# Hybrid decoder step on one core: prompt attention by units of four heads, with V as the stationary operand

## The chip, the core and the metric

One core of a Trainium2 chip runs the whole program as one launch. The metric is device time in microseconds (us). Engines are named as in the profile: PE is TensorE (PEld its weight loads), DVE is VectorE, ACT is ScalarE, POOL is GpSimd, SP is SyncE.

## The reference

One inference step of a two-layer decoder over 512 prompt rows and 8 x 8 sample rows. Layer 0 is SwiGLU, a pooling and gMLP mixer, SwiGLU. Layer 1 is SwiGLU, sparse attention with three branches, SwiGLU. The change touches the prompt's attention alone. There every query sees all keys of the selected and the window branch up to itself (512 rows fit both), so both are plain causal attention with keys and values of their own. Beside them stands a branch over 31 compressed blocks:

```python
s_c = einsum('btghd,bngd->bghtn', q, kc) * scale - slopes * dist_c
p_cmp = masked_softmax(s_c, dist_c >= 0);  o_cmp = einsum('bghtn,bngd->btghd', p_cmp, vc)
# selected (r = 0) and window (r = 1): per head, over keys 0..t
s = einsum('bqghd,bkgd->bghqk', q, k_r) * scale - slopes * dd
o_r = einsum('bghqk,bkgd->bqghd', masked_softmax(s, dd >= 0), v_r)
o = gates[0] * o_cmp + gates[1] * o_slc + gates[2] * o_win;  y = o @ w_out
```

There are 16 query heads in 4 groups, each with 64 dims, and 4 key/value heads.

## The kernel before

The program writes out each engine's queue by hand; the order between engines is set by semaphores alone. Stages follow each other: FFN and mixer of layer 0, FFN and projections of layer 1, the compressed blocks of the prompt, the prompt attention, a pipelined decode loop over eight sample sequences, output projection and FFN.

The prompt attention (L1366 to L1433 on VectorE, L969 to L988 on ScalarE, L1986 to L2039 on TensorE) walks through `UNITS`: for each query tile i (128 rows, i = 0 to 3) one unit "cmp", all 16 heads of the compressed branch at once, then 32 units "full", one per branch r, group pair gp, head h and group g2. A full unit is one head over (i+1) x 128 keys. Its way through the engines:

- `prompt_soft` (L1385): one VectorE instruction adds the distances and takes the row maximum (with a second instruction for its accumulator read), L1387 multiplies the maximum by the slope.
- `prompt_exp` (L940): ScalarE's exponential, in SBUF, with the row sum as accumulator.
- `prompt_transposes` (L2008): P is turned in blocks of 128 x 128 on TensorE into bank 4 or 5; `pt_copy` (L949) on ScalarE brings it back to SBUF.
- the output matmuls (L2030): the turned P is the stationary operand (128 columns), 64 columns of V stream, one matmul a key block.
- `prompt_out` (L1413 to L1419): reciprocal of the sum, times the gate, then scaled and added onto `otok`, rows by tokens.

At the end of a tile, eight transposes (L1961) turn `otok` into the layout of the output projection, and ScalarE and VectorE copy them into `qT` (L917, L1314). The cmp unit has 8 score matmuls (L1993), five VectorE instructions in a row (L1374 to L1381), one exponential over 512 columns (L938), its own reciprocal and gate (L1394 to L1397), four transposes and four matmuls of 256 columns (L2026). TensorE's loop issues, in unit n's turn, the scores of unit n+2, the transposes of n+1 and the outputs of n.

Around it: SyncE's first window and new-V loads for the decode loop (L591 to L596) wait for counts that the prompt units raise; GpSimd's gather of the second key block waits for the tile-end transposes (`pool.wait_ge(t_ready, R0)`). The decode loop counts on the same semaphores, so it carries `NU`, the number of prompt units, as an offset.

Of the kernel before, what the change touches and what calls it, by code (L numbers as in the profile page):

```python
# [11 lines left out]
ALU = mybir.AluOpType  # L12
# [3 lines left out]
P = 128  # L16
# [129 lines left out]
def bass_hybrid_trunk_step(nc, a, consts, cdram, outs):  # L146
# [6 lines left out]
    with ctx:  # L153
# [189 lines left out]
        otok = ptile.rearrange("p (i n) -> p i n", i=2)  # L343
# [58 lines left out]
        t_act = sem("t_act")  # L402
        t_dve = sem("t_dve")
# [25 lines left out]
        def units():  # L429

            out = []
            for i in range(TT):
                out.append(("cmp", i, 0, 0, 0, 0))
                out += [("full", i, r, gp, h, g2) for r in range(2) for gp in range(2) for h in range(HPG) for g2 in range(2)]
            return out
        UNITS = units()
        NU = len(UNITS)

# [13 lines left out]
        def key_slot_read(s, c):  # L454

            return NU + (s * SU + (1 if c == 3 else c + 1) if c >= 3 else (s - 1) * SU + c + 10)
        R0 = 2 * TT
# [4 lines left out]
        assert NU % 6 == 0 and R0 % 2 == 0  # L462
# [11 lines left out]
        def _(sp):  # L474
# [113 lines left out]
            with sp.Fori(0, DB) as b:  # L588
                sp.wait_ge(o_ready, b * SU + (NU - SU + 10))
                apart(sp)  # L590
                sp.dma_start(key_slots[0], cache_win[bass.ds(b, 1)].rearrange("o (p j) k g d -> (o p) (j k g d)", j=4))\  # L591
                    .then_inc(win_full, 16)
                sp.wait_ge(o_done, b * SU + NU)
                sp.dma_start(vnew[0:DT, 0, :], slc_s[bass.ds(b, 1), :, 1].rearrange("o t g d -> (o t) (g d)")).then_inc(vn_full, 16)
                sp.dma_start(vnew[0:DT, 1, :], win_s[bass.ds(b, 1), WIN - DT:WIN, 1].rearrange("o t g d -> (o t) (g d)"))\
                    .then_inc(vn_full, 16)  # L596
# [19 lines left out]
        def _(pool):  # L616
# [129 lines left out]
            pool.wait_ge(t_ready, R0)  # L746
# [25 lines left out]
        def _(act):  # L772
# [141 lines left out]
            def t_round(n, dst, src):  # L914

                act.wait_ge(t_ready, n + 1)
                act.activation(dst, src, ACT.Copy).then_inc(t_act, 1)  # L917

# [50 lines left out]
            def prompt_exp(n):  # L969
                kind, i, r, gp, h, g2 = UNITS[n]  # L970
                sl = slope((2 * gp + g2) * HPG + h)
                if kind == "cmp":
                    exps(n, n % 3, 512, None, None, None)
                else:
                    exps(n, n % 3, (i + 1) * P, sl, ps_nb[:, n % 16:n % 16 + 1], ps_l[:, n % 16:n % 16 + 1])

            prompt_exp(0)
            pt_copy(0, 0, P, 512, bank(4))
            prompt_exp(1)
            for n, (kind, i, r, gp, h, g2) in enumerate(UNITS):  # L980
                if n + 1 < NU:
                    pt_copy(n + 1, (n + 1) % 2, P, 512 if UNITS[n + 1][0] == "cmp" else (UNITS[n + 1][1] + 1) * P,
                            bank(4 + (n + 1) % 2))
                if n + 2 < NU:
                    prompt_exp(n + 2)
                if i > 0 and kind == "cmp" or n + 1 == NU:
                    i0 = i if n + 1 == NU else i - 1
                    t_round(2 * i0, qT[:, 0:4, i0 * P:(i0 + 1) * P], bank(0).rearrange("p (h t) -> p h t", h=HPG))  # L988
# [38 lines left out]
            def k_round(b, o, a):  # L1027
                c = CHUNK[a]
                for gp in range(2):
                    n = b * SR + (o * SR + R0 + 2 * c + gp)  # L1030
                    act.wait_ge(t_ready, n + 1)
                    act.activation(kTc[:, gp, :], bank(gp), ACT.Copy).then_inc(k_act, 1)

            def exp_unit(b, o, a):
                exps(b * SU + (o * SU + NU + a), a % 3, unit_width(a), sl, a_["nb"][:, a:a + 1],
                     a_["ls"][:, COL[a]:COL[a] + 1])

            def copy_unit(b, o, a):
                w = unit_width(a)
                n = b * SU + (o * SU + NU + a)  # L1040
# [65 lines left out]
        def _(dve):  # L1106
# [204 lines left out]
            def t_round(n, dst, src):  # L1311

                dve.wait_ge(t_ready, n + 1)
                return dve.tensor_copy(dst, src).then_inc(t_dve, 1)  # L1314

# [49 lines left out]
            def prompt_soft(n):  # L1365
                kind, i, r, gp, h, g2 = UNITS[n]  # L1366
                dve.wait_ge(sc_ready, n + 1)
                if n >= 3:
                    dve.wait_ge(ptp_ready, n - 2)
                S = sp3[:, n % 3, :]  # L1370
                if kind == "cmp":
                    S3 = S.rearrange("p (u n) -> p u n", u=NH)

                    step(dve.tensor_tensor(S3, bank(2 + n % 2).rearrange("p (u n) -> p u n", u=NH),  # L1374
# [6 lines left out]
                    dve.tensor_tensor(S3, S3, bc(C("uslope")), ALU.mult).then_inc(soft, 1)  # L1381
                    return
                c = n % 16
                w = (i + 1) * P
                step(dve.tensor_tensor_reduce(out=S[:, 0:w], in0=bank(2 + n % 2, w), in1=C("negd")[:, TP - w:TP], scale=1.0,  # L1385
                                              scalar=-3e38, op0=ALU.add, op1=ALU.max, accum_out=ps_mx[:, c:c + 1]))
                dve.tensor_scalar(ps_nb[:, c:c + 1], ps_mx[:, c:c + 1], -slope((2 * gp + g2) * HPG + h), None,  # L1387
                                  ALU.mult).then_inc(soft, 1)

            def prompt_cmp_scale(n):  # L1390

                kind, i, r, gp, h, g2 = UNITS[n]
                dve.wait_ge(p_ready, n + 1)
                step(dve.tensor_reduce(a_["cl"], sp3[:, n % 3, :].rearrange("p (u n) -> p u n", u=NH), AX.X, ALU.add))  # L1394
# [3 lines left out]
                                       a_["cl"].rearrange("p (a h g) -> p a h g", a=2, h=HPG),  # L1398
                                       gates[:, i, 0:NH].rearrange("p (a g h) -> p a h g", a=2, g=2), ALU.mult))

            def prompt_out(n):
                kind, i, r, gp, h, g2 = UNITS[n]
                O = otok[:, i % 2, :]
                if kind == "cmp":
                    dve.wait_ge(o_ready, n + 1)
                    dve.tensor_tensor(O.rearrange("p (u d) -> p u d", u=NH),
                                      psum[:, 6 * 512:8 * 512].rearrange("p (u d) -> p u d", u=NH),
                                      a_["cl"].rearrange("p (u o) -> p u o", o=1).broadcast_to([P, NH, HD]), ALU.mult)\
                        .then_inc(o_done, 1)
                    return  # L1410
                c = n % 16
                dve.wait_ge(p_ready, n + 1)
                step(dve.reciprocal(ps_cf[:, c:c + 1], ps_l[:, c:c + 1]))  # L1413
                gc = (1 + r) * NH + (2 * gp + g2) * HPG + h
                step(dve.tensor_tensor(ps_cf[:, c:c + 1], ps_cf[:, c:c + 1], gates[:, i, gc:gc + 1], ALU.mult))
                dve.wait_ge(o_ready, n + 1)
                dve.wait_ge(o_done, n)
                u = (gp * HPG + h) * 2 + g2
# [828 lines left out]
```

## Time and profile before

| what | us |
|---|---|
| median of 3 runs | 3353.66 (3350.31 to 3354.91) |
| the profiled execution | 3353.04 |
| its span, first to last instruction | 3351.2 |
| PE busy in the span | 3167.2 (95%) |
| PEld busy | 2899.1 (87%) |
| DVE busy | 1309.3 (39%) |
| ACT busy | 1008.5 (30%) |
| POOL busy | 923.0 (28%) |
| the chain that ended last, share on PE | 79% |
| mean granted clock of TensorE | 0.951 |

Most of the span is dense f32 matmul work of the projections (L1677). The prompt attention runs from about 1800 to 2081 us of the span. The granted clock is a share of 2.4 GHz: 0.50 is 1.2 GHz. Busy time of PE counts a matmul until its modelled end, so neighbouring matmuls overlap in it; the distance between two starts says how long one keeps the engine.

### The profile page before, as it was taken

To read this page: it belongs to the slowest core of one execution; us is meant where nothing else is said; L and a number is where in the kernel's file an instruction comes from. 1 tells how busy PE (TensorE), PEld (TensorE's weight loads), DVE (VectorE), ACT (ScalarE), POOL (GpSimd) and SP (SyncE) were. 2 spreads that over 40 slices of the span, in tenths; PEclk is the share of its full clock that TensorE was granted. 3 is DMA by queue.
4 is the path that set the end of the run, shared out by engine and by line. 5 is a ranking of instruction groups with operands and counts; after the bars stand their busy time and mean duration, and the time that the engine had idled before them with its cause. 6 is when DMAs were issued, how large, how long until landed. Compare 5 with 4: busy or idle time off the path is not lost.

```text
span 3351.2 us, 56430 instructions
## 1 busy us (share of the span) xinstructions
PE 3167.2 (95%) x23752; PEld 2899.1 (87%) x23752; DVE 1309.3 (39%) x2867; ACT 1008.5 (30%) x1658; POOL 923.0 (28%) x403
## 2 busy tenths in 40 slices
PE   6999999989999899998999999999999997899997
PEld 6999977789999899998997666978788775799997
DVE  3111334232023411134004665877777762311124
ACT  2111210131121311123112444555555552321122
POOL 2333330053333433434412000111111110333432
PEclk9999999989999899998995799999999989899998
DMA  7233221122323223223342000455555562223320
GB/s 146 68 89 82 66 83 58 53 82 63 95 72 86 64 72 91 76 68 74 82 152 64 1 1 26 176 203 205 200 213 215 214 190 88 69 71 93 82 61 34
DMA packets 365911, 329.36 MB, mean 98 GB/s; under 512 B 60469, under 2 KB 345397, under 8 KB 347920
## 3 DMA queue, kind: packets, MB, share of 16 engines
q1 hardware_dynamic: 322264, 180.59, 19.3%
q0 software_dynamic: 21216, 139.89, 11.8%
q10 hardware_dynamic: 22240, 6.17, 0.9%
q8 instruction: 140, 2.29, 0.3%
q14 instruction: 51, 0.42, 0.0%
HBM read 320.39 MB, written 14.58 MB: 100 GB/s over the span
## 4 chain that ended last, share of the span: by engine, by line
PE 79%; DVE 9%; issue 6%; DMA 3%; POOL 2%; ACT 1%; DVEq 0%; POOLq 0%; ACTq 0%
PE psum L1677 53%; PE psum L1997 3%; PE psum L1908 3%; PE psum L1941 3%; PE psum L1943 2%; PE psum L1942 2%; PE psum L2030 2%; PE psum L2008 2%; PE psum L2106 2%; DMA big<-in_cache_l_slc_kv,idx 2%; POOL w_sp L626 1%; DVE w_room L1448 1%; DVE ch_lo L1319 1%; PE psum L2087 1%; DVE x_lo L1186 1%
## 5 line engine op out<-in xcount | busy, mean ns | idle before, releaser
L1677 PE MATMUL psum<-x_hi,w_sp 128*128 128x288 f32 x5888 | 1041.5, 299 | 40.2 <-DVE x_lo L1186 24.4
L626 POOL TENSOR_TENSOR w_sp<-ring,w_sp 128x2048 fp32r<-128x2048 f32 (+2 forms) x162 | 680.2, 4199 | 1291.2 <-ACT w_sp L786 1291.1
L1677 PEld LDWEIGHTS psum<-x_hi,w_sp 128*128 128x128 f32 x5888 | 879.6, 191 | 44.7 <-issue 23.6
L1677 PE MATMUL psum<-x_lo,w_sp 128*128 128x288 f32 x2944 | 637.4, 298 | 0.0
L1677 PE MATMUL psum<-h_hi,w_sp 128*128 128x288 f32 (+1 forms) x2816 | 502.0, 298 | 0.0
L1677 PEld LDWEIGHTS psum<-x_lo,w_sp 128*128 128x128 f32 x2944 | 480.9, 191 | 0.0
L1677 PEld LDWEIGHTS psum<-h_hi,w_sp 128*128 128x128 f32 (+1 forms) x2816 | 416.7, 189 | 10.5 <-issue 9.9
L786 ACT ACTIVATE w_sp<-ring 128x2048 fp32r<-128x2048 f32 (+1 forms) x162 | 275.7, 1702 | 445.2 <-PE psum L1677 406.6
L1162 DVE TENSOR_TENSOR h_hi<-act_tmp,psum 128x576 f32 (+1 forms) x88 | 66.4, 754 | 861.4 <-ACT act_tmp L825 861.4
L1941 PE MATMUL psum<-ch_hi,w_hi 128*128 128x256 f32 (+1 forms) x1056 | 322.2, 305 | 5.9 <-issue 3.2
L825 ACT ACTIVATE act_tmp<-psum 128x576 f32<-128x576 f32 x88 | 57.4, 652 | 853.3 <-PE psum L1677 853.3
L1943 PE MATMUL psum<-ch_hi,w_lo 128*128 128x256 f32 (+1 forms) x1056 | 303.5, 287 | 0.0
L1942 PE MATMUL psum<-ch_lo,w_hi 128*128 128x256 f32 (+1 forms) x1056 | 303.5, 287 | 0.0
L1677 PE MATMUL psum<-h_lo,w_sp 128*128 128x288 f32 (+1 forms) x1408 | 301.5, 296 | 0.0
L1125 DVE SCALAR_TENSOR_TENSOR yT<-yT,psum 128x576 f32<-128x576 f32 (+1 forms) x80 | 60.3, 754 | 492.0 <-PE psum L1677 492.0
L1941 PEld LDWEIGHTS psum<-ch_hi,w_hi 128*128 128x128 f32 x1056 | 206.9, 196 | 23.7 <-issue 8.9
L1677 PEld LDWEIGHTS psum<-h_lo,w_sp 128*128 128x128 f32 (+1 forms) x1408 | 226.5, 189 | 0.0
L922 ACT ACTIVATE ch_hi<-w_room 128x512 fp32r<-128x512 f32 (+1 forms) x264 | 163.6, 621 | 154.5 <-DVE w_room L1448 134.4
L1942 PEld LDWEIGHTS psum<-ch_lo,w_hi 128*128 128x128 f32 x1056 | 207.3, 196 | 0.2
L1943 PEld LDWEIGHTS psum<-ch_hi,w_lo 128*128 128x128 f32 x1056 | 207.0, 196 | 0.0
L1448 DVE STREAM_TRANSPOSE w_room<-ring 128x512 f32<-128x512 f32 x256 | 180.3, 705 | 10.8 <-PE psum L1943 4.2
L1319 DVE TENSOR_TENSOR ch_lo<-w_room,ch_hi 128x512 fp32r<-128x512 f32 (+1 forms) x264 | 175.5, 666 | 3.3 <-ACT ch_hi L922 3.3
(270 smaller groups left out, 3696.3 us busy)
## 6 DMA issues: line engine op xcount, KB each, us to landing
ring<-in_w_ffn_in SPq DMA_DIRECT2D x168, 512.0 KB
ring<-in_w_ffn_out SPq DMA_DIRECT2D x32, 640.0 KB
ring<-in_w_ffn_out SPq DMA_DIRECT2D x32, 384.0 KB
ring<-in_w_ffn_out SPq DMA_DIRECT2D x32, 320.0 KB
extras<-in_cache_l_win_kv SPq DMA_DIRECT2D x8, 1024.0 KB, 6.7
out<-in_cache_l_win_kv SPq DMA_DIRECT2D x1, 8064.0 KB
ring<-in_w_in_even SPq DMA_DIRECT2D x6, 1024.0 KB
ring<-in_w_in_odd SPq DMA_DIRECT2D x6, 1024.0 KB
```

What stands on the lines that cost most here:

```text
L626: pool.tensor_tensor(w_sp[:, u % 2, 1, 0:w], ring[:, slot, 0:w], w_sp[:, u % 2, 0, 0:w].bitcast(F32), ALU.subtract).then_inc(lo_ready, 1)
L786: act.activation(w_sp[:, U % 2, 0, 0:w], ring[:, slot, 0:w], ACT.Copy).then_inc(hi_ready, 1)
L922: act.activation(ch_hi[:, u, :, 0:n], ch_raw[:, u, :, 0:n], ACT.Copy).then_inc(ch_high, 1)
L1319: dve.tensor_tensor(ch_lo[:, u, :, 0:n], ch_raw[:, u, :, 0:n], ch_hi[:, u, :, 0:n].bitcast(F32), ALU.subtract)\
L1448: dve.transpose(ch_raw[:, pl].rearrange("p k (t c) -> p t k c", t=2), chunk_pairs[G % 2][:, :, c0:c0 + 256].rearrange("p t (k c) -> p t k ...
L1677: last = pe.matmul(out[:, c], lhsT, rhs[:, c * TH:(c + 1) * TH], start=start, stop=stop)
L1908: last = pe.matmul(psum[:, o0 * 512 + i * 256:o0 * 512 + (i + 1) * 256], xs[:, k, t0:t0 + P], ws[:, k, :], start=k == 0 and j == 0, stop=k ...
L1941: pe.matmul(out, w1_hi[:, v, r, 2 * pl + dh, :], hi, start=pl + dh + r == 0, stop=False)
L1942: pe.matmul(out, w1_hi[:, v, r, 2 * pl + dh, :], lo, start=False, stop=False)
L1943: last = pe.matmul(out, w1_lo[:, v, r, 2 * pl + dh, :], hi, start=False, stop=pl + dh + r == 5)
L1997: last = pe.matmul(bank(2 + n % 2, (i + 1) * P), qT[rows, gp * HPG + h, i * P:(i + 1) * P], kT[rows, r, gp, 0:(i + 1) * P], start=True, st ...
L2008: last = pe.transpose(bank(4 + n % 2)[:, j * P:(j + 1) * P], sp3[:, n % 3, j * P:(j + 1) * P], ident)
```

## The change

The prompt attention is ordered anew; the arithmetic is the same.

- A full unit is now four heads: two pairs p = 0, 1, each with both groups g2 of a pair gp (`prompt_units`). Per gp and head pair hp the order is full (r = 0), cmp, full (r = 1); there are 32 full units and 16 cmp units. The compressed scores, maximum and exponential are still made once a tile, with the first cmp unit; a cmp unit is one transpose and four small matmuls.
- Scores of a pair: two matmuls one behind the other on the two row halves, into banks 2p and 2p+1.
- The maximum (`prompt_max`) multiplies by the slope inside the same instruction.
- After the exponential VectorE scales P itself by gate / sum (`prompt_coef`), in SBUF.
- A key block of four heads is a step: four transposes into one bank (4 or 5 in turns), one copy of 512 columns (even steps by ScalarE, odd ones by VectorE, `prompt_copy`), two products with V as the stationary operand (64 columns) and 256 columns of turned P streaming, into the lower and the upper 64 partitions.
- All branches and key blocks add up in PSUM banks 6 and 7, already in the layout of the output projection; `otok`, its additions and the tile-end transposes go.
- P of the full units lies in three rooms of 2048 columns, the compressed P in `pts`.
- SyncE's loop over sample sequences is written out; its first loads no longer wait for the prompt units. GpSimd's second gather waits for the last transposes. The decode loop's counts lose their offset.

```diff
+            out = []
+            for i in range(TT):
+                for gp in range(2):
+                    for hp in range(2):
+                        out += [("full", i, gp, 0, hp), ("cmp", i, gp, 0, hp), ("full", i, gp, 1, hp)]
...
+        STEPS_OF = [1 if u[0] == "cmp" else u[1] + 1 for u in UNITS]
...
-            with sp.Fori(0, DB) as b:
-                sp.wait_ge(o_ready, b * SU + (NU - SU + 10))
...
+            for b in range(DB):
+                if b > 0:
+                    sp.wait_ge(o_ready, b * SU - SU + 10)
...
-            pool.wait_ge(t_ready, R0)
+            pool.wait_ge(ps_turned, NSTEP)
...
+                for g2 in range(2):
+                    c = head_col(n, 2 * p + g2)
+                    S = head_room(n, 2 * p + g2, (i + 1) * P)
+                    act.wait_ge(ps_max, heads_through(n, p) - 1 + g2)
+                    act.activation(S, S, ACT.Exp, scale=-1.0, bias=ps_nb[:, c:c + 1], accum_out=ps_l[:, c:c + 1]).then_inc(ps_exp, 1)
...
+            for n, (kind, i, gp, r, hp) in enumerate(UNITS):
+                prompt_copy(STEP0[n])
                 if n + 1 < NU:
+                    prompt_exp(n + 1, 1)
...
+                for q in range(STEP0[n] + 1, STEP0[n + 1]):
+                    prompt_copy(q)
                 if n + 2 < NU:
+                    prompt_exp(n + 2, 0)
...
+                for g2 in range(2):
+                    c = head_col(n, 2 * p + g2)
+                    dve.tensor_tensor_reduce(out=head_room(n, 2 * p + g2, w), in0=bank(2 * p + g2, w), in1=C("negd")[:, TP - w:TP],
+                                             scale=-slope((2 * gp + g2) * HPG + 2 * hp + p), scalar=3e38, op0=ALU.add, op1=ALU.min,
+                                             accum_out=ps_nb[:, c:c + 1]).then_inc(ps_max, 1)
...
+                c = head_col(n, 2 * p)
+                dve.wait_ge(ps_exp, heads_through(n, p))
+                step(dve.reciprocal(ps_cf[:, c:c + 2], ps_l[:, c:c + 2]))
+                kind, i, gp, r, hp = UNITS[n]
+                for g2 in range(2):
+                    S = head_room(n, 2 * p + g2, (i + 1) * P)
+                    gate = (1 + r) * NH + (2 * gp + g2) * HPG + 2 * hp + p
+                    ins = dve.tensor_scalar(S, S, ps_cf[:, c + g2:c + g2 + 1], gates[:, i, gate:gate + 1], ALU.mult, ALU.mult)
+                ins.then_inc(ps_scaled, 1)
...
+            for n, (kind, i, gp, r, hp) in enumerate(UNITS):
+                prompt_copy(STEP0[n])
+                if n + 1 < NU:
+                    prompt_cmp_coef(n + 1)
+                    prompt_coef(n + 1, 0)
+                    if STEPS_OF[n] == 1:
+                        prompt_coef(n + 1, 1)
...
                 if n + 2 < NU:
+                    prompt_max(n + 2, 0)
+                if STEPS_OF[n] > 1:
+                    prompt_copy(STEP0[n] + 1)
+                    if n + 1 < NU:
+                        prompt_coef(n + 1, 1)
+                if n + 2 < NU:
+                    prompt_max(n + 2, 1)
+                for q in range(STEP0[n] + 2, STEP0[n + 1]):
+                    prompt_copy(q)
...
+                    for g2 in range(2):
+                        rows = slice(g2 * HD, (g2 + 1) * HD)
+                        last = pe.matmul(bank(2 * p + g2, (i + 1) * P), qT[rows, gp * HPG + 2 * hp + p, i * P:(i + 1) * P],
+                                         kT[rows, r, gp, 0:(i + 1) * P], start=True, stop=True)
...
+                pe.wait_ge(ps_copied[q % 2], q // 2 + 1)
...
+                    for g2 in range(2):
+                        g = 2 * gp + g2
+                        last = pe.matmul(O[g2 * HD:(g2 + 1) * HD, hp * 256:(hp + 1) * 256], vtk[:, r, j, g * HD:(g + 1) * HD],
+                                         sp3[:, q % 3, g2 * 256:(g2 + 1) * 256], start=r + j == 0, stop=r == 1 and j == i)
+                last.then_inc(ps_product, 1)
...
+            for n in range(NU):
+                for q in range(STEP0[n], STEP0[n + 1]):
+                    if q + 1 < NSTEP:
+                        prompt_transposes(q + 1)
+                    prompt_products(q)
+                    if n + 2 < NU:
+                        if q == STEP0[n]:
+                            prompt_scores(n + 2, 0)
+                        if q == min(STEP0[n] + 1, STEP0[n + 1] - 1):
+                            prompt_scores(n + 2, 1)
```

`prompt_transposes` of a unit's first step waits until both pairs of that unit are scaled, and each later one until the bank is copied. Queues are first in, first out on every engine.

## Rows read from the trace of the kernel before

**Rows 1.** Busy time by stretch, the four query tiles; columns: engines busy, clock, DMA share.

```profile
1800.40:1858.10 57.70, 53.65 (x183) 41.05 (x184) 34.66 (x194) 21.61 (x95) 0.00 (x0) 0.50 0.03 12
1858.10:1915.90 57.80, 55.53 (x289) 40.49 (x289) 41.20 (x205) 29.70 (x100) 0.00 (x0) 0.86 0.00 1
1915.90:1987.60 71.70, 69.33 (x385) 48.38 (x385) 45.47 (x205) 36.46 (x100) 0.00 (x0) 0.95 0.00 1
1987.60:2080.60 93.00, 90.19 (x507) 62.11 (x507) 51.21 (x211) 44.65 (x104) 0.00 (x0) 0.96 0.03 12
```

**Rows 2.** Busy time by stretch, cut where the granted clock changes in tiles 1, 2.

```profile
1873.70:1915.90 42.20, 42.20 (x243) 29.68 (x241) 33.03 (x179) 25.70 (x89) 0.00 (x0) 1.00 0.00 1
1915.90:1928.40 12.50, 10.13 (x46) 7.72 (x46) 7.25 (x25) 4.07 (x11) 0.00 (x0) 0.73 0.00 0
1928.40:1987.60 59.20, 59.20 (x341) 40.66 (x340) 38.22 (x180) 32.39 (x89) 0.00 (x0) 1.00 0.00 1
```

**Rows 3.** Timeline of one head in tile 3; columns: start, duration, engine, line, instruction.

```profile
2061.51 1.12 PE L1997 MATMUL psum<-big 64*128 64x512 f32 x2
...
2062.56 0.66 PE L2008 MATMUL psum<-cst,w_room 128*128 128x128 f32 x4
2062.67 0.69 DVE L1385 CUSTOM_DVE_ANT_0 w_room<-psum,cst 128x512 f32<-128x512 f32 x1 [0.71 <-PE psum L1997]
...
2063.06 1.00 PE L2030 MATMUL psum<-big,w_room 128*128 128x64 f32 x8
...
2063.29 0.08 DVE L1385 DVE_READ_ACCUMULATOR2_ANT stat<- 128x1 f32 x1
...
2063.99 0.69 PE L1997 MATMUL psum<-big 64*128 64x512 f32 x1
```

**Rows 4.** Timeline of TensorE in the decode loop: matmuls on two column halves.

```profile
2407.49 0.65 PE L2106 MATMUL psum<-x_room,big 128*64 128x255 f32 x4
2408.07 0.65 PE L2148 MATMUL psum<-extras,w_room 128*32 128x64 f32 x32
...
2426.54 1.08 PE L2106 MATMUL psum<-big 128*64 128x512 f32 x4
```

**Rows 5.** Groups by line, prompt attention; after the bar: busy us, mean ns, idle before.

```profile
L1385 DVE CUSTOM_DVE_ANT_0 w_room<-psum,cst 128x512 f32<-128x512 f32 x32 | 22.1, 691 | 22.2 <-PE psum L1997 22.1
L940 ACT ACTIVATION_READ_ACCUMULATOR w_room<-w_room,stat 128x1 f32 x128 | 24.3, 190 | 0.0
L940 ACT ACTIVATE w_room<-w_room,stat 128x512 f32<-128x512 f32 x32 | 22.8, 712 | 0.6 <-DVE stat L1387 0.6
L949 ACT ACTIVATE w_room<-psum 128x512 f32<-128x512 f32 x36 | 21.5, 597 | 43.6 <-PE psum L2008 43.6
L940 ACT ACTIVATE w_room<-w_room,stat 128x128 f32<-128x128 f32 x32 | 12.6, 393 | 0.4 <-DVE stat L1387 0.4
L1385 DVE CUSTOM_DVE_ANT_0 w_room<-psum,cst 128x128 f32<-128x128 f32 x32 | 9.3, 291 | 10.9 <-PE psum L1997 10.9
L1314 DVE COPY big<-psum 128x512 f32<-128x512 f32 x4 | 2.7, 686 | 1.6 <-PE psum L1961 1.6
```

**Rows 6.** Groups by line, whole span: VectorE multiplications by scalars held per partition.

```profile
L1264 DVE TENSOR_SCALAR big<-psum,x_room 128x512 f32<-128x512 f32 x4 | 3.2, 810 | 0.1
...
L1557 DVE TENSOR_SCALAR w_room<-w_room,act_tmp 128x255 f32<-128x255 f32 x8 | 2.8, 353 | 0.3
...
L1595 DVE TENSOR_SCALAR act_tmp<-act_tmp,big 128x9 f32<-128x9 f32 x8 | 1.9, 232 | 0.3
```

**Rows 7.** Timeline of the stage's start: the first compressed unit.

```profile
1800.43 3.67 PE L1993 MATMUL psum<-act_tmp,big 128*128 128x64 f32 x16 [1.26 <-DVE stat L1359]
...
1804.14 0.69 DVE L1374 TENSOR_TENSOR w_room<-psum,cst 128x512 f32<-128x512 f32 x1 [3.77 <-PE psum L1993]
...
1807.25 0.63 ACT L938 ACTIVATE w_room<-w_room 128x512 f32<-128x512 f32 x1 [9.73 <-DVE w_room L1381]
```

**Rows 8.** Timeline of TensorE at tile 2's compressed unit.

```profile
1918.39 0.91 PE L1997 MATMUL psum<-big 64*128 64x384 f32 x2
1921.67 1.12 PE L2008 MATMUL psum<-cst,w_room 128*128 128x128 f32 x4 [2.37 <-ACT w_room L938]
```

More of the change, by code:

```diff
@@ L1380, in prompt_soft, with prompt_cmp_coef @@
                     step(dve.tensor_tensor(S3, S3, bc(a_["cm"]), ALU.subtract))
-                    dve.tensor_tensor(S3, S3, bc(C("uslope")), ALU.mult).then_inc(soft, 1)
+                    dve.tensor_tensor(S3, S3, bc(C("uslope")), ALU.mult).then_inc(ps_max, 1)
                     return
-                c = n % 16
+                f = FULLS.index(n)
+                if p == 0 and f >= 3:
+                    dve.wait_ge(ps_turned, STEP0[FULLS[f - 3] + 1])
                 w = (i + 1) * P
[L1385 to L1394, printed above, removed]
+                apart(dve)
+                for g2 in range(2):
[3 more added lines that the diff above has]
+                                             accum_out=ps_nb[:, c:c + 1]).then_inc(ps_max, 1)
+            def prompt_cmp_coef(n):
+                kind, i, gp, r, hp = UNITS[n]
+                if kind != "cmp" or gp + hp > 0:
+                    return
+                dve.wait_ge(ps_exp, heads_through(n, 0))
+                step(dve.tensor_reduce(a_["cl"], pts[:, i % 2, :].rearrange("p (u n) -> p u n", u=NH), AX.X, ALU.add))
                 step(dve.tensor_scalar(a_["cl"], a_["cl"], 1e-30, None, ALU.max))
@@ L1437, in _ @@
+            prompt_rows(TT - 1)
             dve.wait_ge(gr_in, 16 * 3)
@@ L1955, in _ @@
             last.then_inc(hb_ready, 1)
-            def t_round(n, even, tiles, free=0):
-                pe.wait_ge(t_act if even else t_dve, n - free)
-                for out, src in tiles:
-                    last = pe.transpose(out, src, ident[0:src.shape[0], 0:src.shape[0]])
-                return last.then_inc(t_ready, 1)
             pe.wait_ge(q_free, 13)
@@ L1984, in _, with prompt_scores @@
             pe.wait_ge(cv_sb, 2)
[L1986 to L1989 removed]
+            def prompt_scores(n, p):
+                if (n, p) not in ITEMS:
+                    return
+                kind, i, gp, r, hp = UNITS[n]
+                if pair_used(n, p):
+                    pe.wait_ge(ps_max, pair_used(n, p))
                 if kind == "cmp":
@@ new lines, in prompt_products @@
+            def prompt_products(q):
+                n = UNIT_OF[q]
+                kind, i, gp, r, hp = UNITS[n]
+                O = bank(6 + gp)
+                pe.wait_ge(ps_copied[q % 2], q // 2 + 1)
+                if kind == "cmp":
+                    for h2 in range(2):
+                        for g2 in range(2):
+                            c = h2 * P + g2 * HD
+                            last = pe.matmul(O[g2 * HD:(g2 + 1) * HD, (2 * hp + h2) * P:(2 * hp + h2 + 1) * P],
+                                             vcb[:, gp, c:c + HD], sp3[:, q % 3, 0:P], start=False, stop=False)
+                else:
+                    j = q - STEP0[n]
+                    if i > 0 and r + hp + j == 0:
+                        pe.wait_ge(ps_out[gp], i)
+                    for g2 in range(2):
+                        g = 2 * gp + g2
+                        last = pe.matmul(O[g2 * HD:(g2 + 1) * HD, hp * 256:(hp + 1) * 256], vtk[:, r, j, g * HD:(g + 1) * HD],
+                                         sp3[:, q % 3, g2 * 256:(g2 + 1) * 256], start=r + j == 0, stop=r == 1 and j == i)
+                last.then_inc(ps_product, 1)
```

273 lines of the change are left out of this document (136 added, 137 removed).

## Prediction

> **What bounds the kernel now.** The engine shares of the page (TensorE 95%, VectorE 39%) are means over many stages, so the first view to read is busy time by stretch, cut where the prompt attention begins, where its query tile i changes and where it ends [rows 1]. The reader sees 57.7, 57.8, 71.7 and 93.0 us for i = 0 to 3, 280.2 us in all, with TensorE busy for 268.7 of them and VectorE for 172.5. What other stages compute is not edited, so the forecast is the stage's new length.
>
> Second, the order of one head in tile 3 [rows 3]: scores from 2061.51, transposes from 2062.56, outputs from 2063.06 until the next scores at 2063.99. That is 2.48 us a head without a gap on TensorE: 1.05 for scores over 512 keys, 0.50 for four transposes, 0.93 for four P blocks as stationary operand. VectorE starts on the scores 1.16 us after TensorE does. So TensorE bounds the stage before, and four heads cost it 9.9 us.
>
> Third, the granted clock [rows 1, 2]: 0.50 (1.2 GHz) through all of tile 0, full only from 1873.7 on, then with two dips of which rows 2 show the first: 0.73 over 12.5 us, where TensorE stood idle 2.37 us for the compressed unit's exponential [rows 8].
>
> **What each part costs.** For tile 3 at full clock, from single rows.
> - Scores (S): a pair of heads on the two row halves. No row before has two row halves one behind the other. Bounds: both in the 1.05 of one, or 0.85 more (its two passes at 0.43). Column halves do run side by side: four instructions over 512 columns on two halves end in 1.08 us, and the same over 255 columns in 0.65, so the second half adds nothing to its own two passes of 0.43 a 512 columns [rows 4]. That is the nearest row, so I take 1.05, and 1.16 until VectorE has them. The Trainium skill (TensorEngine Tiling (Array Packing), Key Properties) says that tiles run matmuls in parallel; by it too a pair would cost 1.05. No run here shows it for row halves yet.
> - Transposes (T) of one key block for four heads: 0.50 [rows 3].
> - Product (P) with V stationary, 256 columns on two column halves: the row of this shape starts 0.58 us ahead of its successor [rows 4], 0.43 of it streaming. At 1.2 GHz T and P therefore take 0.43 more each, 0.93 and 1.01.
> - TensorE's sum for four heads in tile 3: 2 x 1.05 + 4 x (0.50 + 0.58) = 6.4 us against 9.9. On TensorE alone the change would win.
> - VectorE, maximum of a pair (m): two reductions, each 0.62 until its accumulator read and 0.08 for that, so 1.40; over 128 keys 0.60 [rows 3, 5].
> - VectorE, coefficients of a pair (k), new: the reciprocals, 0.2, then two scalings of P in SBUF. 255 columns with one scalar take 0.353, 9 columns 0.232, so 0.49 ns a column, 0.48 for 512. A second scalar adds about 0.05 (two add 0.124: the 0.810 row against the copy's 0.686) [rows 5, 6]. So k = 0.2 + 2 x 0.53, less their overlap: 1.2 us, and 0.8 over 128 keys. Bounds for one scaling: 0.48, or the 0.81 of a scaling read from PSUM; I take the SBUF row.
> - Copy of a step (c): VectorE 0.69, ScalarE 0.60, in turns. Exponentials of a pair (e) on ScalarE, each with its accumulator read: 1.6, over 128 keys 0.9 [rows 5].
> - Removed: per head the slope multiply, the gate multiply and the scaled add on VectorE, and the eight output transposes a tile. They lay beside TensorE's work or are in its 2.48.
> - Compressed scores: still one VectorE block of 3.1 us a tile, from 1804.14 until ScalarE has it at 1807.25 [rows 7]; the P scaling behind it falls where VectorE waits anyway. With the wait for their scores I add 4 us a tile. At the start: two score pairs at low clock 1.3, compressed scores 3.7 [rows 7], the block 3.1, k twice 1.6: 9.7 us.
> - Moved loads: SyncE's first window and new-V loads go ahead of the stage, where DMA engines are 0 to 3% busy [rows 1]; behind them SyncE only waits for the decode loop. GpSimd's gather of the second key block waits for the last transposes instead of the output transposes, and its chunk loads stand behind it as before, so they move with the stage's end. Both nothing; if the gather's new place were later against the end, its successors would be late by that much, a microsecond or two.
>
> **The order of the queues.** This decides. A group is full unit A, compressed unit C, full unit B. In A's turn TensorE issues T(next step) P(this step) S(B), S only behind the first product. In C's turn it issues T(B) P(C) S(A'). VectorE has no coefficients in A's turn, because the unit behind A is C; it waits for S(B). So the work is a chain, which I add up for tile 3:
> 1. P, T, P, S(B, first pair): 0.58 + 0.50 + 0.58 + 1.16 = 2.82.
> 2. m 1.40, then A's second copy 0.69, which stands behind m on VectorE: 4.91.
> 3. That copy frees P, and S of the second pair: 0.58 + 1.16: 6.65. m: 8.05.
> 4. A's last copy 0.69 and k twice, 2.4: 11.1. (e has ended by then.)
> 5. T(B) 0.50, which waits for both k, P(C) 0.58, S(A') 1.16: 13.4.
> 6. m twice 2.8: 16.2. Copy 0.69, k, k, copy 0.69: 20.0.
> So 20.0 us for eight heads against 8 x 2.48 = 19.8. For 384 keys (S 0.95, m 1.14, k 1.05, last copy gone) the same links give 17.0, and 15.6 in the groups where two of the copies fall to ScalarE; mean 16.3. For 256 keys (S 0.74, m 0.86, k 0.93) 14.0 and 13.6, mean 13.8.
>
> Tile 0, low clock, one step a unit. A's turn: T 0.93, the product before it 1.01, T(C) 0.3, P 1.01, S of both pairs 1.35, m 0.6, e 0.9, k 0.8: 6.9. B's turn: T 0.93, P(C) 1.01, S 1.35, m 0.6, a copy 0.6, e 0.9, k 0.8: 6.2. So 13.1 a group.
>
> Stage at the clock of before: tile 0 is 9.7 + 4 x 13.1 = 62; tile 1 is 4 + 4 x 13.8 = 59; tile 2 is 4 + 4 x 16.3 = 69; tile 3 is 4 + 80 + 1.5 for the last copies = 85.5. Sum 275.5, that is 4.7 less than now.
>
> **The clock.** Rows 2 and 8 show it falling where TensorE stood for 2.4 us, four such places at most in the stage before. In the chain TensorE stands about that long in steps 2 and 4 of each of 16 groups. So I expect less full clock than now. A group wholly at 1.2 GHz costs more by the streaming on its links. Tile 1: nine links of 0.43, 3.9. Tile 2: six of 0.43 and three of 0.64, 4.5, up to 7.2 where TensorE also becomes late in step 6. Tile 3: six of 0.43 and three of 0.85, 5.1, up to 9. Four groups each: 16, 18 to 29, 20 to 36. I take tile 1 low as a whole and tiles 2 and 3 for half the time, at mid values: 16 + 12 + 14 = 42. Stage 317.5, so 37 us more than now. The profiled execution took 3353.0 us (its span 3351.2 and 1.8 around it), 0.6 below the median of the runs, so 3390 by it and **3391** against the median.
>
> **Rivals.**
> - The clock stays as it is now: 4.7 less, 3349. For it: in tile 2 it stayed full over a stretch of 59 us [rows 2]. Against: TensorE had no gaps there.
> - Low clock to the end: 16 + 24 + 28 = 68, so 3353.7 - 4.7 + 68 = 3417. If the score halves don't run side by side (the change then doesn't do what it says): three S on each group's chain, 12 x (0.85 + 0.64 + 0.43) = 23 and 5 in tile 0, 28 more at full clock and 51 at low: up to 3468 with both. For it: no row has row halves. Against: column halves do it.
> - The other side: VectorE is never short of scores and its own work sets the time. Per group 4 m, 4 k and half the copies: 6.6, 8.9, 11.2 and 13.5 us for the four tiles, 161 in all, 22 for the compressed scores, 3 for the final copies: 186, so 94 less, 3260; a partial overlap lies between. It decides from the point where S(B) is there as VectorE ends its last copy, 2.8 us earlier than step 1 has it. Against: nothing in A's turn is left for VectorE to do meanwhile. The Trainium skill (TensorEngine Tiling (Array Packing), PSUM Bottleneck) says that tiling speeds up TensorE but not PSUM evacuation, which may become the bottleneck; by it the time would be this rival's. The copies are here 2 or 3 times 0.69 in a chain of 20, so I hold the waits to be longer.
>
> **Chances.** Chain with the clock in between (3375 to 3410): 0.45. Low clock or score halves in sequence (3410 to 3468): 0.27. Clock as now (3346 to 3360): 0.13. VectorE's own work, wholly or partly (3260 to 3346): 0.15. About 0.2% (6.7 us) is what can be told from no change here. That makes faster 0.15, same 0.13, slower 0.72. The range leaves out the upper end of the second case and the fuller half of the last: 3335 to 3440.
>
> **What will show it.** Right: VectorE idle before its reductions, waiting for the score line, some 2 to 3 us twice a group; a group of tile 3 at 20 us or more; granted clock in tiles 1 to 3 well under 0.9; score pairs whose two matmuls start together. Wrong: VectorE busy above 85% of the stage; tile 3 under 80 us; TensorE without gaps.

## The result: slower by 1.1%

| | before | changed kernel |
|---|---|---|
| median | 3351.98 us (4 runs) | 3386.96 us (3377.25 to 3392.55, 4 runs) |
| ratio | | 1.0106 (95%: 1.0087 to 1.0125) |
| profiled execution, its span | 3353.04, 3351.2 | 3377.25, 3375.4 |

The changed kernel is 35 us slower by the medians; a second series of the two side by side gave a ratio of 1.0107 (1.0091 to 1.0122). The forecast was 37 us.

The answer to [rows 1]: busy time by stretch in the changed kernel, cut at the start of the stage and at each tile's compressed scores; columns as there.

```profile
1786.90:1855.00 68.10, 38.82 (x193) 24.24 (x193) 30.32 (x142) 18.96 (x80) 0.00 (x0) 0.55 0.00 1
1855.00:1929.20 74.20, 49.95 (x239) 26.93 (x237) 35.51 (x129) 22.71 (x75) 0.00 (x0) 0.67 0.00 1
1929.20:2011.00 81.80, 57.07 (x303) 28.30 (x301) 45.91 (x138) 29.71 (x82) 0.00 (x0) 0.85 0.00 1
2011.00:2107.50 96.50, 73.64 (x378) 35.90 (x376) 51.25 (x132) 30.94 (x76) 0.94 (x1) 0.83 0.00 1
```

The stage lasts 320.6 us where it lasted 280.2. TensorE's busy time fell from 268.7 to 219.5, as the change promises, and yet every tile is longer: TensorE now stands still for 101 us of the stage. VectorE is busy for 163.0 us, 51%. The clock is lower in tiles 1 to 3 than in [rows 1] (0.67, 0.85, 0.83 against 0.86, 0.95, 0.96).

Who waits for whom in the stage (engine, the waiting line, its releaser; total us, times, longest):

```profile
DVE w_room L1441 <- PE psum L2074: 77.4, 32, 5.7
DVE big L1441 <- PE psum L2074: 40.4, 15, 4.6
...
PE psum L2093 <- DVE w_room L1471: 47.2, 20, 4.7
PE psum L2115 <- DVE w_room L1482: 25.8, 22, 1.9
PE psum L2093 <- DVE big L1471: 18.6, 8, 3.3
```

L1441 is the maximum, L2074 the score matmuls, L2093 the transposes, L1471 the scaling of P, L2115 the products, L1482 VectorE's copy. Each engine waits for the other, in turns: VectorE 118 us for scores, TensorE 66 us for scaled P and 26 for VectorE's copies. That is a chain of work through both. One turn of it in tile 3, the answer to [rows 3], by the timeline (start, duration, engine, line):

```profile
2065.01 0.69 DVE L1482 COPY w_room<-psum 128x512 f32<-128x512 f32 x1 [0.22 <-PE psum L2093]
...
2066.07 0.65 PE L2115 MATMUL psum<-w_room,big 128*64 128x256 f32 x4
...
2066.66 0.66 PE L2093 MATMUL psum<-cst,w_room 128*128 128x128 f32 x4
...
2067.24 0.65 PE L2115 MATMUL psum<-w_room,big 128*64 128x256 f32 x4
2067.82 1.13 PE L2074 MATMUL psum<-big 64*128 64x512 f32 x4
2068.88 0.66 PE L2093 MATMUL psum<-cst,w_room 128*128 128x128 f32 x4
2069.18 0.69 DVE L1441 CUSTOM_DVE_ANT_0 big<-psum,cst 128x512 f32<-128x512 f32 x1 [3.48 <-PE psum L2074]
...
2070.41 0.69 DVE L1482 COPY w_room<-psum 128x512 f32<-128x512 f32 x1
...
2071.15 0.65 PE L2115 MATMUL psum<-w_room,big 128*64 128x256 f32 x4 [1.61 <-DVE w_room L1482]
...
2071.73 1.13 PE L2074 MATMUL psum<-big 64*128 64x512 f32 x4
...
2073.06 0.69 DVE L1441 CUSTOM_DVE_ANT_0 big<-psum,cst 128x512 f32<-128x512 f32 x1 [1.97 <-PE psum L2074]
...
2074.28 0.69 DVE L1482 COPY w_room<-psum 128x512 f32<-128x512 f32 x1
...
2075.08 1.00 DVE L1471 TENSOR_SCALAR big<-big,stat 128x512 f32<-128x512 f32 x2
...
2076.24 1.00 DVE L1471 TENSOR_SCALAR big<-big,stat 128x512 f32<-128x512 f32 x2
2077.30 0.66 PE L2093 MATMUL psum<-cst,big 128*128 128x128 f32 x4 [1.62 <-DVE big L1471]
2077.89 0.89 PE L2107 MATMUL psum<-w_room,stat 128*64 128x128 f32 x8
```

These are steps 1 to 4 of the prediction. From the end of VectorE's last copy for the unit before (2065.70) TensorE does a product, transposes, a product and only then the scores of B (2067.82); VectorE has stood 3.48 us by the time they are there. Its copy stands behind the two maxima, TensorE waits 1.61 us for it, and the second score pair waits behind that product. T(B) starts at 2077.30: 11.6 us for the four steps, 11.1 forecast. And the clock falls next: the eight small products behind T(B), the last line, last 0.89 us; in the run with idle matmuls below they last 0.66 at full clock.

### The profile page after: what moved, and what is told of

It reads as the page before. It is cut to its first block, busy times and chain, and to the rows that moved or that the text cites. A ratio compares the mean times of both kernels' runs of the same rounds, so it can differ in the third digit from the quotient of the medians.

```text
span 3375.4 us, 55162 instructions
## 1 busy us (share of the span) xinstructions
PE 3098.9 (92%) x23496; PEld 2804.6 (83%) x23496; DVE 1298.5 (38%) x2595; ACT 977.8 (29%) x1574; POOL 922.7 (27%) x403
## 4 chain that ended last, share of the span: by engine, by line
PE 77%; DVE 11%; issue 6%; DMA 3%; ACT 2%; POOL 1%; DVEq 0%; POOLq 0%; ACTq 0%
PE psum L1757 52%; PE psum L2021 3%; PE psum L1988 3%; PE psum L2023 2%; PE psum L2022 2%; PE psum L2199 2%; DMA big<-in_cache_l_slc_kv,idx 2%; PE psum L2074 2%; PE psum L2179 1%; PE psum L2115 1%; PE psum L2093 1%; DVE w_room L1527 1%; DVE x_lo L1240 1%; DVE ch_lo L1368 1%; POOL w_sp L664 1%
## 5 line engine op out<-in xcount | busy, mean ns | idle before, releaser
L1757 PE MATMUL psum<-x_hi,w_sp 128*128 128x288 f32 x5888 | 1032.5, 297 | 40.2 <-DVE x_lo L1240 25.1
L1757 PEld LDWEIGHTS psum<-x_hi,w_sp 128*128 128x128 f32 x5888 | 873.2, 191 | 44.5 <-issue 23.0
L1757 PE MATMUL psum<-x_lo,w_sp 128*128 128x288 f32 x2944 | 632.9, 297 | 0.0
L1757 PE MATMUL psum<-h_hi,w_sp 128*128 128x288 f32 (+1 forms) x2816 | 499.5, 297 | 0.1
L1757 PEld LDWEIGHTS psum<-x_lo,w_sp 128*128 128x128 f32 x2944 | 478.4, 191 | 0.0
L1757 PEld LDWEIGHTS psum<-h_hi,w_sp 128*128 128x128 f32 (+1 forms) x2816 | 414.7, 188 | 10.8 <-issue 10.5
L1757 PE MATMUL psum<-h_lo,w_sp 128*128 128x288 f32 (+1 forms) x1408 | 300.0, 295 | 0.0
L1757 PEld LDWEIGHTS psum<-h_lo,w_sp 128*128 128x128 f32 (+1 forms) x1408 | 225.6, 188 | 0.0
```

Source lines behind the costliest of these rows:

```text
L1757: last = pe.matmul(out[:, c], lhsT, rhs[:, c * TH:(c + 1) * TH], start=start, stop=stop)
```

## The experiments

All ran the same work as the changed kernel in the stage, or more; medians are of 4 to 12 runs, ratios against the kernel before on the same chip. The runs come from several chips, so a difference of medians across two runs is a little less sure than one of their ratios. Stage lengths (first scores to last products, 315.8 us in the profiled execution of the first run below) are from one execution each; the four runs in the changed order that give TensorE nothing more to do lie between 315.8 and 321.3, so 5 us of a stage can't be told from nothing.

**The changed kernel once more.**

> The changed kernel itself, as the measure for the other runs on the same chip. Every theory: 3378 to 3393 us, 1.0% over the kernel before.

3382.78 us (ratio 1.0107). Where a run below is set against the changed kernel, it is this one.

**More work for VectorE where it waits.**

```diff
             def prompt_max(n, p):
...
+                if kind == "full" and n > 2 and p == 0:
+                    for k in range(2):
+                        c = (2 * FULLS.index(n) + k) % 16
+                        dve.tensor_reduce(ps_mx[:, c:c + 1], C("negd")[:, 0:512], AX.X, ALU.max)
                 dve.wait_ge(ps_scores, items_through(n, p))
```

> Two idle reductions over 512 constants (0.69 us each by the reductions of that size in the trace) go in front of VectorE's wait for the first score pair of each full unit but two: 30 x 1.38 = 41 us more work for VectorE. Theory 'chain of waits': VectorE stands 2.5 to 4.4 us at these places, so the time stays within 5 us of the changed kernel. Rival 'VectorE's own work sets the time': about 41 us more, 3428.

3389.62 us, ratio 1.0119 (1.0102 to 1.0135): 7 us above the run beside it, where I had allowed 5, and 3 above the first series; the intervals overlap. VectorE was busy for 198.4 us of the stage in place of 163.0, and the stage took 321.0: as in the first profile (320.6), 5 more than in the run beside it. So of 35 us more work at most 7 show. The timeline of VectorE shows why:

```profile
2076.72 1.27 DVE L1422 TENSOR_REDUCE stat<-cst 128x1 f32<-128x512 f32 x2
2080.28 0.69 DVE L1445 CUSTOM_DVE_ANT_0 big<-psum,cst 128x512 f32<-128x512 f32 x1 [2.29 <-PE psum L2078]
```

The idle work lies in the wait, and VectorE still waits 2.29 us behind it. VectorE's own work does not set this stage's time.

**The early loads put back.**

```diff
                 if b > 0:
                     sp.wait_ge(o_ready, b * SU - SU + 10)
+                else:
+                    sp.wait_ge(ps_product, NSTEP - 5)
...
                     sp.wait_ge(cv_ready, 2)
+                    sp.wait_ge(ps_product, NSTEP)
```

> SyncE's first window and new-V loads wait again for the last products of the prompt attention; nothing else is changed against the changed kernel. My step 'moved loads cost nothing': the time stays within 3 us. Rival: the stretch behind the stage became 3 us shorter through the early loads, and becomes 3 us longer again.

3388.60 us, ratio 1.0118 (1.0102 to 1.0133): 6 us above the run beside it, where I had allowed 3, with intervals that overlap. The rival put its 3 us behind the stage, and there the trace shows none: the difference of the single executions lies in the stage (321.3 for 315.8), at a spread that the changed kernel has itself. In the trace the stretch from the stage's end to the program's is 1268.4 us, against 1267.9 in the changed kernel and 1270.6 in the kernel before. So the moved loads cost and bring nothing that can be seen behind the stage.

**Idle matmuls in TensorE's gaps.**

```diff
+                if q == STEP0[n]:
+                    if kind == "full" and q > 0 and (i == 0 or r == 1):
+                        for _ in range(2):
+                            pe.matmul(out, qT[:, gp * HPG, i * P:(i + 1) * P], kT[:, 0, gp, 0:512], start=True, stop=True)
+                    pe.wait_ge(ps_scaled, items_through(cmp_unit(i), 0) if kind == "cmp" else items_through(n, 1))
```

> TensorE gets two idle matmuls over 512 columns (0.85 us each at full clock, 1.7 at 1.2 GHz) in the gap ahead of each unit's first transposes (all units of tile 0, the second unit of a group after that), into the bank that these transposes then overwrite. Gaps there are 1.6 to 3.2 us. Theory 'chain, with 42 us of lower clock on top': if the granted clock of the stage rises above 0.9, tiles 1 to 3 lose 20 to 42 us and the time is 3335 to 3365; if the clock stays, 0 to 10 us more, since at 1.2 GHz the two last a little longer than the gap. Rival 'the clock costs nothing, since TensorE waits anyway': the clock rises and the time stays within 5 us.

3375.64 us, ratio 1.0078 (1.0064 to 1.0092): 7 us faster than the changed kernel by the medians, 10 by the ratios (3 to 17 with both intervals), and a stage of 300.4 us in place of 316.2 in the single executions, to the end of the last product. The mean granted clock of the stage went from 0.74 to 0.84, short of the 0.9 of the expectation, and the time stayed above its 3365. What this run gives is groups of one clock. First the changed kernel (its second run), then this one; windows from one compressed transposition to the next, one group each, of tiles 0, 2 and 3:

```profile
1828.68:1842.44 13.76, 8.11 (x43) 4.79 (x42) 5.36 (x29) 4.05 (x18) 0.00 (x0) 0.50 0.00 1
1994.47:2010.26 15.79, 11.31 (x75) 5.54 (x74) 9.47 (x31) 6.61 (x18) 0.00 (x0) 1.00 0.00 1
2063.61:2085.50 21.89, 16.81 (x92) 7.86 (x90) 11.27 (x31) 8.39 (x21) 0.00 (x0) 0.84 0.00 0
```

```profile
1826.35:1837.03 10.68, 8.45 (x51) 4.18 (x50) 5.57 (x30) 3.93 (x18) 0.00 (x0) 1.00 0.01 2
1947.60:1963.45 15.85, 13.19 (x79) 6.22 (x78) 9.48 (x31) 6.61 (x18) 0.00 (x0) 1.00 0.00 0
2050.22:2070.21 19.99, 16.43 (x95) 7.45 (x94) 11.25 (x31) 8.39 (x21) 0.00 (x0) 1.00 0.01 1
```

In tile 0 the clock rose to its full level (2.4 GHz) after the first idle matmuls and stayed there for the next two groups; the second group of the tile takes 10.68 us in place of 13.76 at 1.2 GHz, with the same links. In tile 2 the clock of these groups was full in both kernels, and they take the same. In tile 3 the full clock gives 19.99, the mixed one 21.9. So the lower clock cost 1.9 to 3.1 us in these groups. The chain stands beside it: at full clock, too, a group of tile 3 takes 20 us.

The groups of tiles 2 and 3 shown here are those in which VectorE makes the compressed copy. The groups of tile 3 in which ScalarE makes it were never at full clock throughout; in the changed kernel (the first profile) such a group looks like this:

```profile
2029.47:2051.64 22.17, 16.23 (x91) 7.28 (x90) 13.10 (x35) 8.41 (x22) 0.00 (x0) 0.92 0.00 1
```

The whole stage shows how much is not the clock: the kernel before, and then this run, with the same mean clock:

```profile
1800.40:2080.60 280.20, 268.70 (x1358) 192.03 (x1359) 172.54 (x811) 132.42 (x396) 0.00 (x0) 0.84 0.02 7
```

```profile
1801.78:2102.14 300.36, 230.40 (x1180) 114.87 (x1180) 162.38 (x539) 102.24 (x312) 0.93 (x1) 0.84 0.00 1
```

20 us are left at a mean clock of 0.84 in both. The clock is spread otherwise over the tiles, and in some groups the idle matmuls themselves delay the transposes (at 2031.67 in tile 3 these follow without a wait for VectorE), so this is an estimate of what the order costs.

**Scores two full units ahead.** The same instructions in another order; `f` is the number of the full unit, `NF` how many there are, and ScalarE's exponentials follow likewise:

```diff
-                    if n + 2 < NU:
+                    f = FULLS.index(n) if n in FULLS else NF
+                    if f + 2 < NF:
                         if q == STEP0[n]:
-                            prompt_scores(n + 2, 0)
+                            prompt_scores(FULLS[f + 2], 0)
...
-                    prompt_coef(n + 1, 0)
+                    prompt_coef(FULLS[f + 1], 0)
...
-                    prompt_max(n + 2, 0)
+                    prompt_max(FULLS[f + 2], 0)
```

> Same instructions as the changed kernel in another order: TensorE, VectorE and ScalarE now count by full units. In the turn of full unit f TensorE issues the scores of full unit f+2, VectorE takes their maximum and has the coefficients of unit f+1 beside it, whether or not a compressed unit stands between; the compressed unit's turn holds its own transposes, copy and products alone. Theory 'chain of waits': the wait for S(B) in A's turn goes, and a group takes what its busiest engine needs. TensorE at full clock: tile 3 4 x 1.06 + 8 x 1.17 + 0.9 = 14.5, tile 2 11.5, tile 1 8.2; VectorE 13.5, 11.2, 8.9; tile 0 at 1.2 GHz 8.1. With one or two us of waits left: 10 + 4 x (9 + 10 + 13 + 16) = 202 for a stage of 320, so 118 less, 3265, up to 3310 where the clock stays low in tiles 1 and 2. Rival 'the low clock sets the time': TensorE's links stay at 1.2 GHz for half the time and the gain stays under 25 us, 3360.

3342.32 us, ratio 0.9979 (0.9962 to 0.9995): 40 us faster than the changed kernel, from order alone; the stage is 269.7 us. The rival gave under 25, though the clock stayed low in tiles 0 and 1 here too (the stage's mean is 0.79). My expectation was 118, or 73 (3310) with a low clock, and so far off that another link must have become the last. The timeline of a unit in tile 3 has it:

```profile
2035.92 0.69 DVE L1450 CUSTOM_DVE_ANT_0 big<-psum,cst 128x512 f32<-128x512 f32 x1 [4.30 <-PE psum L2093]
...
2037.15 0.69 DVE L1491 COPY w_room<-psum 128x512 f32<-128x512 f32 x1
...
2037.89 0.65 PE L2134 MATMUL psum<-w_room,big 128*64 128x256 f32 x4 [1.61 <-DVE w_room L1491]
```

VectorE's copy still stands behind the maxima, and the next score pair behind the product that waits for it: step 2 of the chain, which I had counted away with step 1.

**All copies on ScalarE, in the changed kernel's order.**

```diff
-                if q % 2 == 1:
-                    return
...
-                act.activation(sp3[:, q % 3, 0:w], bank(4, w), ACT.Copy).then_inc(ps_copied[0], 1)
+                act.activation(sp3[:, q % 3, 0:w], bank(4 + q % 2, w), ACT.Copy).then_inc(ps_copied[q % 2], 1)
```

> The changed kernel's order, but ScalarE makes all copies of turned P; VectorE loses 40 of them (0.69 us each) and 8 short ones (0.29), 30 us of work. Theory 'chain': the copy no longer stands behind the maximum (steps 2 to 4), so the second score pair follows the first at once: 2 to 3.5 us less a group in tile 3, 1.5 to 2.5 in tile 2, under 1 in tiles 0 and 1: 18 to 25 us less, 3360. Rival 'VectorE's own work': 30 us less, in every tile by its copies (tile 0 none but 1.1).

3382.40 us, ratio 1.0090 (1.0076 to 1.0105): no difference from the changed kernel by the medians, 6 us less by the ratios, with intervals that overlap. That is against the rival once more, for VectorE lost 24 us of busy time (138.5 in place of 163.0). It is against my own number, too. The link moved to another queue:

```profile
2056.83 0.08 DVE L1439 DVE_READ_ACCUMULATOR2_ANT stat<- 128x1 f32 x1
...
2058.84 0.60 ACT L1024 ACTIVATE w_room<-psum 128x512 f32<-128x512 f32 x1 [1.63 <-PE psum L2085]
...
2059.33 0.71 ACT L1016 ACTIVATE w_room<-w_room,stat 128x512 f32<-128x512 f32 x1
...
2062.44 0.17 DVE L1464 RECIPROCAL stat<-stat 128x2 f32<-128x2 f32 x1 [0.37 <-ACT w_room L1016]
...
2063.70 0.66 PE L2085 MATMUL psum<-cst,w_room 128*128 128x128 f32 x4 [3.48 <-DVE w_room L1469]
```

The maximum of the first head was there at about 2056.9, but ScalarE had A's copies first in its queue and began the exponentials at 2059.33; VectorE then waits for them, and TensorE stands 3.48 us in one piece. By groups it is a gain and a loss: against the second run of the changed kernel the three whole groups of tile 3 take 65.6 us for 68.5, those of tile 2 50.3 for 51.9, those of tile 1 53.1 for 50.6. In tile 1 the granted clock was lower (0.50 to 0.60 in these groups, 0.65 to 0.80 there); that it cost those 2.6 us is likely, not shown.

**Both.**

> Both: scores two full units ahead and all copies on ScalarE. Theory 'chain': with the waits gone VectorE (10 us a group of tile 3) is no longer near TensorE (14.5), so 0 to 15 us less than with the scores ahead alone. Rival 'VectorE's own work': 30 us less.

3286.79 us, ratio 0.9823 (0.9809 to 0.9837): 96 us faster than the changed kernel and 1.8% faster than the kernel before. Neither number fits: the two edits give 40 and 0 alone, and 96 together. Its stage, cut at each tile's last products (so not where the changed kernel's was cut above):

```profile
1802.10:1856.85 54.75, 36.93 (x208) 24.28 (x208) 30.30 (x141) 21.63 (x87) 0.00 (x0) 0.62 0.04 18
1856.85:1912.46 55.61, 45.37 (x252) 23.30 (x248) 32.42 (x127) 29.19 (x91) 0.00 (x0) 0.80 0.00 1
1912.46:1965.26 52.80, 50.41 (x316) 24.46 (x312) 38.77 (x126) 35.13 (x95) 0.00 (x0) 0.97 0.01 1
1965.26:2021.07 55.81, 53.55 (x339) 25.14 (x336) 33.53 (x98) 36.86 (x89) 0.68 (x1) 1.00 0.00 1
```

219.0 us. In tiles 2 and 3 TensorE is busy for 96% of the time, at a clock of 0.97 and 1.00. A group of tile 3 takes 15.1 to 15.2 us; TensorE's own sum by the expectation of the run before was 14.5. This is what the change was worth on TensorE all along: eight heads in 15.1 us where eight times 2.48 made 19.8.

**The copy ahead of the maximum, still on VectorE.** To tell the place of the copy from the load of VectorE:

```diff
+                if STEPS_OF[n] > 1:
+                    prompt_copy(STEP0[n] + 1)
                 if f + 2 < NF:
                     prompt_max(FULLS[f + 2], 0)
                 if STEPS_OF[n] > 1:
-                    prompt_copy(STEP0[n] + 1)
```

> As scores_ahead, with one line moved: VectorE makes the copy of a unit's second step before the maximum of the first score pair, not behind it. VectorE's work stays the same to the instruction. In scores_ahead TensorE waits 1.6 us for this copy in each full unit of tile 3. Theory 'chain': most of what ahead_and_scalar gained over scores_ahead comes from this link, so 1.6 us for each of 24 full units of tiles 1 to 3, and some clock with it: 30 to 45 us less than scores_ahead, 3300 to 3312. Rival 'VectorE had too much work, and ScalarE took 30 us of it': no gain, 3342.

3318.05 us, ratio 0.9904 (0.9887 to 0.9920): 24 us less than scores_ahead with VectorE's work the same to the instruction, where the rival gave nothing and I 30 to 45. I had counted 24 units, but VectorE copies the odd steps alone, and the second step is odd in 12 of the 24 full units of tiles 1 to 3; in the other 12 the line that moved does nothing. In tile 3 those others wait for VectorE's copy of their third step, which still stands behind the second pair's maxima:

```profile
2036.16 0.69 DVE L1491 COPY w_room<-psum 128x512 f32<-128x512 f32 x1
...
2036.91 0.65 PE L2135 MATMUL psum<-w_room,big 128*64 128x256 f32 x4 [1.72 <-DVE w_room L1491]
```

TensorE's waits for copies, in scores_ahead, in this run and with all copies on ScalarE (engine, line, releaser; total us, times, longest):

```profile
PE psum L2134 <- DVE w_room L1491: 33.8, 24, 3.7
```

```profile
PE psum L2135 <- DVE w_room L1491: 24.0, 18, 3.6
```

```profile
PE psum L2126 <- ACT w_room L1029: 6.7, 9, 1.5
```

The stage of this run is 247.4 us long at a mean clock of 0.84, the third order with that mean clock: 280.2 before, 300.4 in the changed order with idle matmuls. The 31 us from here to all copies on ScalarE are not split: the place of the remaining copies and VectorE's lighter load changed together there, and no run moved those copies alone.

**The best order with TensorE's gaps filled in tiles 0 and 1.**

```diff
+                    if kind == "full" and q > 0 and i < 2:
+                        pe.matmul(out, qT[:, gp * HPG, i * P:(i + 1) * P], kT[:, 0, gp, 0:512], start=True, stop=True)
```

> As ahead_and_scalar, with one idle matmul over 512 columns ahead of the first transposes of each full unit in tiles 0 and 1, and two behind the first compressed scores. Theory 'the clock still costs something in tiles 0 and 1' (granted clock 0.62 and 0.80 there): if it rises, a group of tile 0 goes from 10.5 us to the 7.6 that scores_ahead shows for one group at clock 0.97, and tile 1 loses 1 to 2 us a group: 10 to 15 us less, 3273. Rival 'the idle matmuls, 0.85 us each, lie on the path': tile 1 gets 0 to 6 us longer, and the sum is within 5 us.

3291.75 us, ratio 0.9825 (0.9810 to 0.9841): no difference, where I expected 10 to 15 us. The clock did rise, to 1.00 through nearly all of tile 1, but a group there takes 11.2 to 11.9 us for 12.1 to 14.0, and the stage is 3 us shorter, less than the medians can tell. Tile 0's last group at clock 1.00 took 8.7 us, not 7.6, and the first whole group of tile 2 lost 2.6 us (15.2 at 0.89, for 12.6 at 1.00). My reading, not shown by a run: with TensorE off the path for part of a group, faster matmuls buy only their share of it.

## Why the prediction was right

**The chain carries it**: it says why a TensorE with less to do won nothing. At full clock the forecast for a group was 20.0 us in tile 3 and 15.6 for the shorter kind of tile 2; the groups of clock 1.00 measure 19.99 and 15.8. The other kind of group was seen at a clock of about 0.9 only: 22.2 us in tile 3, and in tile 2 19.0 (second run) where 17.0 was forecast for full clock. Of the single prices, some were off and cancelled:

| | taken | measured |
|---|---|---|
| score pair, until TensorE's next work | 1.05 | 1.06 |
| score pair, until VectorE starts on it | 1.16 | 1.36 (2067.82 to 2069.18) |
| maximum of a pair | 1.40 | 1.23 (2069.18 to 2070.41) |
| transposes, product | 0.50, 0.58 | 0.58, 0.58 |
| coefficients of a pair | 1.2 | 1.15 (reciprocal to reciprocal, 2074.89 to 2076.04) |

The two row halves run side by side: a pair costs what one head costs in [rows 3], so the rival of score halves in sequence is out. One scaling takes 0.544 us (mean of 24 over 512 columns), near the SBUF row of [rows 6], far from the one out of PSUM.

**By tile**, forecast with its clock and measured: 62 and 68.1, 75 and 74.2, 81 and 81.8, 99.5 and 96.5; 317.5 and 320.6 together. The sum is better than its terms, and that it came within 3 us is in part luck:

- Tile 0 was mis-sized by 6 us. At low clock a group takes 13.8, not 13.1: T and P keep TensorE 1.05 us each there, where I had 0.93 and 1.01. The fourth group, which already makes the next tile's longer scores, takes 15.1, and transposes and a product of 2.1 us stand behind it; I had neither.
- The change from tile to tile was mis-sized: 4 us for the compressed scores. The three groups across a tile's start are 25.3, 26.4 and 30.7 us long (from one compressed transposition to the next), 8 to 11 above the mean of their neighbours, 28 together where I had 12; part of it may be the clock, which was 0.57, 0.81 and 0.72 over them. In tile 2 this is hidden, because its three whole groups measure 17.9 us on average where I had 19.3 with the clock.
- The clock in tile 3 was mis-sized the other way. The three whole groups measure 22.2 us, 2.2 over the 20.0 of the sum, about 9 for four groups where I took 14.

**The clock** came as forecast in kind: 0.67 to 0.85 in tiles 1 to 3, and lower from the places where TensorE stands for VectorE's scaling. But it is a part, and I had it as the whole: the forecast put the order alone at 275.5 us, 4.7 less than before, and 42 us on the clock. The idle matmuls raised the mean clock to that of the kernel before and took 16 us off the stage; 20 were left. An estimate from these two is therefore that less than half of the stage's 40 us is the clock and the rest the order with its tile starts. No run had the changed order at the clock of before tile by tile, so the split stays open; the sum of the two came out right, its split probably not.

**VectorE's own work**, the rival on the other side, is out for the changed order: 35 us more of it cost at most 7, 24 us less gave at most 6. The Trainium skill (TensorEngine Tiling (Array Packing), PSUM Bottleneck) has eviction as what may bound a tiled TensorE; here it was a bound first by its place in the queue: with the scores ahead, moving 12 copies forward gave 24 us at the same amount of work. Whether its amount has a part in the other 31 us is open. The point from which I let that rival decide was wrong, too: with the scores ahead the copy behind the maximum held the chain, and the time was only 0.2% below the kernel before; with that gone in half of the units it was 1.0% below, with all copies away from VectorE 1.8%.

**The moved loads** cost nothing that shows behind the stage, as forecast.

**What showed it**: VectorE idle 3.48 and 1.97 us before its maxima in A's turn, and 4.46 in C's at low clock; a group of tile 3 above 20 us; score pairs at one head's price. "Well under 0.9" held for tile 1; 0.83 and 0.85 in the others are under it.

## What to carry to other kernels

Where an edit moves work between engines, write out the queues of one period and add up the links; busy sums only say what a perfect order could reach. A unit without work for an engine, put between two that have it, can lengthen a wait if the look-ahead counts units and not work; counting by work gave 40 us here. Cutting one link of such a chain tells little of the next cut: two edits worth 40 us and nothing alone were worth 96 together, so after each, read again which wait ends last.

## What the hardware showed unexpectedly

The same dense matmul code ran at two paces with the granted clock at 1.00 in both. A stretch of the first FFN (L1677 before, L1757 after), in the profiled executions of the kernel before and of the changed one:

```profile
100.00:350.00 250.00, 250.00 (x1877) 250.00 (x1876) 42.19 (x50) 45.54 (x36) 95.12 (x22) 1.00 0.28 79
```

```profile
100.00:350.00 250.00, 250.00 (x1926) 250.00 (x1924) 44.05 (x53) 47.94 (x38) 95.33 (x23) 1.00 0.29 81
```

TensorE started 1877 matmuls in 250 us in the one and 1926 in the other, 2.6% more, without a gap in either. The other nine traces of this case have 1877 or 1878 there, the second run of the changed kernel among them, so the pace does not go with the kernel. Another stretch (3000 to 3200 us) has 1502 in both, and 1541 in that second run. That is why the changed kernel's profiled span is only 24 us longer although its stage is 40 longer: it reached the stage 13.5 us earlier (1786.9 for 1800.4), through code that the change does not touch. What sets the pace these runs do not show; single spans are therefore no measure for changes of this size, stretches of the same work are.
